# Norm and transposes of x1, block by block, inside the w_out and gate stages

## What was changed

The four norms become per-block work. `x1_block_a` (reduce, sqrt, reciprocal, scale, add x, cast) follows each block of the last w_out piece; `x1_block_b` (the transposes and their copies) follows one block behind, and the last one follows the second block of the first gate piece. The cast to bf16 is on GpSimd instead of ScalarE. `p_prep` moves from the x1 piece to the head of the third w_out piece. `x1_stats` and `x1_all` go away.

```diff
         def piece_wout(T, ws, i):
             if i == 0:
                 x_reload(T)
+            if i == 2:
+                p_prep(T)
             for b in range(NB):
...
+                if i == 3:
+                    x1_block_a(T, b)
+                    if b >= 1:
+                        x1_block_b(T, b - 1)
+            if i == 3:
+                T["_x1last"] = [lambda: x1_block_b(T, NB - 1)]
...
+        def x1_block_a(T, b):
+            ysb = [("ys", b, i_) for i_ in range(4)]
+            yt, yr = col(C_YT + b), col(C_YR + b)
+            S.add("dve", lambda e: e.reduce_sum(out=yt, in_=stt[:, C_YSSQ + 4 * b:C_YSSQ + 4 * b + 4], axis=AX.X),
+                  reads=[("st", C_YSSQ + 4 * b + j) for j in range(4)], writes=[("st", C_YT + b)])
+            S.add("dve", lambda e: e.tensor_scalar(out=yr, in0=yt, scalar1=1.0 / D, scalar2=EPS, op0=ALU.mult, op1=ALU.add),
+                  reads=[("st", C_YT + b)], writes=[("st", C_YR + b)])
+            S.add("act", lambda e: e.sqrt(out=yr, in_=yr), reads=[("st", C_YR + b)], writes=[("st", C_YR + b)])
+            S.add("dve", lambda e: e.reciprocal(out=yr, in_=yr), reads=[("st", C_YR + b)], writes=[("st", C_YR + b)])
+            S.add("dve", lambda e: e.scalar_tensor_tensor(out=ys[:, b, :], in0=ys[:, b, :], scalar=yr, in1=postg[:, :],
+                                                          op0=ALU.mult, op1=ALU.mult),
+                  reads=ysb + [("st", C_YR + b), "postg"], writes=ysb)
+            S.add("dve", lambda e: e.tensor_tensor(out=ys[:, b, :], in0=ys[:, b, :], in1=xrl[b], op=ALU.add),
+                  reads=ysb + [("xrl", b)] + (["RB"] if b < 3 else [("hb", 0), ("hb", 1)]), writes=ysb)
+            S.add("pool", lambda e: e.tensor_copy(out=x1b[:, b % 2, :], in_=ys[:, b, :]), reads=ysb, writes=[("x1b", b % 2)])
+
+        def x1_block_b(T, b):
+            for half in range(2):
+                k = bank()
+                def f_tr(e, half=half, k=k, b=b):
+                    for c in range(8):
+                        ins = e.transpose(...)       # as before
+                S.add("pe", f_tr, reads=[("x1b", b % 2), "ident"], writes=[("ps", k)])
+                pr, pw = phase("GU", ("x", id(T)))
+                def f_cp(...): ...                   # as before
+                S.add("act", f_cp, reads=[("ps", k)] + pr, writes=[("x1T", b, half)] + pw)
...
         def piece_pg(T, ws, wps, i):
...
                 gidx = i * NB + b
+                if gidx == 1 and T.get("_x1last"):
+                    T["_x1last"].pop(0)()
...
             def p_x1(ws, T=T, ti=ti):
                 T["_wps"][0] = load_wpe(0)
-                p_prep(T)
-                x1_stats(T)
-                x1_all(T)
+
                 T["_s0next"] = stage0(tiles[ti + 1], as_list=True) if ti + 1 < len(tiles) else []
```

More of the change, by code:

```diff
@@ L751, in x_reload @@
                           writes=[("xrl", b), ("hb", 0), ("hb", 1)], dma_key=("xrl", b))
[L753 to L786, removed]
@@ new lines, in x1_block_b, with f_cp @@
+        def x1_block_b(T, b):
[3 more added lines that the diff above has]
+                    for c in range(8):
+                        ins = e.transpose(out=psb[k][:, c * 128:(c + 1) * 128],
+                                          in_=x1b[:, b % 2, (half * 8 + c) * 128:(half * 8 + c + 1) * 128],
+                                          identity=ident[:, :])
+                    return ins
+                S.add("pe", f_tr, reads=[("x1b", b % 2), "ident"], writes=[("ps", k)])
+                pr, pw = phase("GU", ("x", id(T)))
+                def f_cp(e, k=k, half=half, b=b):
+                    o = x1T[:, half * 8:half * 8 + 8, b * 128:(b + 1) * 128]
+                    i_ = psb[k][:, :].rearrange("p (c t) -> p c t", c=8)
+                    return e.copy(out=o, in_=i_)
+                S.add("act", f_cp, reads=[("ps", k)] + pr, writes=[("x1T", b, half)] + pw)
```

## The computation

```python
y = jnp.concatenate([a, m], axis=-1) @ w_out
x = x + rms_norm(y, post_g)                       # "x1"
x = x + jax.nn.sigmoid(x @ w_pg) * (p @ w_pe)     # the gate; p has 256 columns
```

## The kernel as it stood

| | before |
|---|---|
| time, median of 2 runs | 5891.71 us (5887.16 to 5896.25) |
| the profiled execution | 5888.54 us, span 5887.0 us (core 3) |
| PE busy | 5019.5 us, 85% |
| DVE busy | 2182.1 us, 37% |
| ACT busy | 2593.3 us, 44% |
| POOL busy | 555.3 us, 9% |
| chain that ended last | PE 74%, DMA 8%, DVE 7%, ACT 5%, issue 5% |

### Its profile

The page is one execution under the profiler, slowest core; times in us unless marked ns, Lnnn a source line. Parts: engine busy times, 40 slices in busy tenths (PEclk is TensorE's granted clock), DMA queues, the critical chain, the costliest instruction groups (busy, mean ns, idle before and its releaser), DMA issues.

```text
span 5887.0 us, 72209 instructions; the slowest of 8 cores (5863.3 to 5887.0 us)
## 1 busy us (share of the span) xinstructions
PE 5019.5 (85%) x25306; PEld 2385.3 (41%) x25306; DVE 2182.1 (37%) x3641; ACT 2593.3 (44%) x3688; POOL 555.3 (9%) x710
## 2 busy tenths in 40 slices
PE   1423799898989989898998989899998989899898
PEld 0101344444444444444444444444444444444443
DVE  1112434343343434334344433334343433424342
ACT  2223344545444454544444464443445454444543
POOL 0000011010101101010100102010110101011010
PEclk8766899899999999899998999999999989999999
DMA  6666544435444453544444443444444354444433
GB/s 170 223 212 221 199 172 161 173 142 185 158 167 176 157 185 129 188 158 164 183 163 172 158 177 147 173 174 174 161 158 184 137 185 158 167 184 154 185 139 147
DMA packets 157443, 1003.60 MB, mean 170 GB/s; under 512 B 16544, under 2 KB 37280, under 8 KB 90144
## 3 DMA queue, kind: packets, MB, share of 16 engines
q1 hardware_dynamic: 157088, 998.97, 46.5%
HBM read 890.92 MB, written 108.00 MB: 170 GB/s over the span
## 4 chain that ended last, share of the span: by engine, by line
PE 74%; DMA 8%; DVE 7%; ACT 5%; issue 5%; SPq 1%; DVEq 0%; ACTq 0%
PE ps L490 22%; PE ps L479 19%; PE ps L718 16%; PE ps L825 10%; DVE sb_ys L757 3%; DMA sb_ys<-w_out 2%; DMA sb_ys<-w_in 2%; DMA sb_ys<-w_pg 2%; PE ps L656 1%; PE ps L650 1%; PE ps L628 1%; DVE sb_ys L760 1%; PE ps L831 1%; DMA sb_XH<-xb 1%; ACT L839 1%
## 5 line engine op out<-in xcount | busy, mean ns | idle before, releaser
L490 PE MATMUL ps<-sb_RB,sb_wr 128*128 128x512 bf16 x6144 | 1379.7, 381 | 39.0 <-ACT sb_XH L577 27.5
L479 PE MATMUL ps<-sb_wr,sb_RB 128*128 128x512 bf16 x5536 | 1241.1, 382 | 44.2 <-ACT sb_XH L577 28.3
L825 PE MATMUL ps<-sb_wr,sb_GU 128*128 128x512 bf16 x4096 | 957.8, 388 | 61.7 <-ACT sb_NN L839 61.6
L718 PE MATMUL ps<-sb_wr,sb_XH 128*128 128x512 bf16 x4096 | 916.6, 387 | 58.9 <-DVE sb_XH L704 58.7
L490 PEld LDWEIGHTS ps<-sb_RB,sb_wr 128*128 128x128 bf16 x6144 | 603.3, 98 | 772.6 <-issue 54.3
L479 PEld LDWEIGHTS ps<-sb_wr,sb_RB 128*128 128x128 bf16 x5536 | 534.8, 98 | 652.3 <-issue 61.6
L718 PEld LDWEIGHTS ps<-sb_wr,sb_XH 128*128 128x128 bf16 x4096 | 406.2, 100 | 564.2 <-issue 103.1
L825 PEld LDWEIGHTS ps<-sb_wr,sb_GU 128*128 128x128 bf16 x4096 | 403.0, 100 | 558.4 <-issue 124.5
L724 ACT COPY sb_ys<-ps 128x512 f32<-128x512 f32 x256 | 150.1, 586 | 710.9 <-PE ps L718 710.9
L670 DVE RECIPROCAL sb_Rr<-sb_Rr 128x512 f32<-128x512 f32 x128 | 429.1, 3353 | 13.2
L841 DVE TENSOR_TENSOR sb_NN<-ps,sb_NN 128x512 f32<-128x512 f32 x256 | 176.0, 687 | 614.9 <-ACT sb_NN L839 592.4
(11 more groups left out here) (98 smaller groups left out, 4791.9 us busy)
## 6 DMA issues: line engine op xcount, KB each, us to landing
sb_wr<-win_s SPq DMA_DIRECT2D x165, 2048.0 KB, 7.8
sb_wr<-wout_s SPq DMA_DIRECT2D x64, 2048.0 KB, 7.8
sb_wr<-wpg_s SPq DMA_DIRECT2D x64, 2048.0 KB, 8.3
sb_XH<-xa SPq DMA_DIRECT2D x46, 1024.0 KB, 10.1
sb_ys<-w_in SPq DMA_DIRECT2D x44, 1024.0 KB, 10.1
sb_XH<-xb SPq DMA_DIRECT2D x44, 1024.0 KB, 9.9
ya<-sb_ys SPq DMA_DIRECT2D x32, 1024.0 KB, 7.2
yb<-sb_ys SPq DMA_DIRECT2D x32, 1024.0 KB, 5.1
```

What stands on the lines that cost most here:

```text
L479: ins = e.matmul(psum[k][:, 0:ncols], lhsT=hT[:, kc, slot * 128:(slot + 1) * 128], rhs=wr[:, ws, kc * 512 + c0:kc * 512 + c0 + ncols], sta ...
L490: ins = e.matmul(psum[k][:, :], lhsT=wr[:, ws, kc * 512 + cg * 128:kc * 512 + (cg + 1) * 128], rhs=hT[:, kc, hl * 128:hl * 128 + 512], sta ...
L718: ins = e.matmul(psum[k][:, :], lhsT=amT[:, fc, b * 128:(b + 1) * 128], rhs=wr[:, ws, fc * 512:(fc + 1) * 512], start=(fc == 0), stop=(fc ...
L825: ins = e.matmul(psum[kA][:, :], lhsT=x1T[:, kc, b * 128:(b + 1) * 128], rhs=wr[:, ws, kc * 512:(kc + 1) * 512], start=(kc == 0), stop=(kc ...
```

## On the chip

Change in run time: +3.0%.

The kernel became slower: ratio 1.0301 to the kernel before, 95% interval 1.0268 to 1.0334. Here and in the experiments, ratios and times leave out the executions in which one die ran at a lower clock; where only such a one was profiled, a core of the other die is read. The execution in the profile after took 6056.09 us, span 6054.5 us (core 1), against 5888.54 and 5887.0 before.

What follows compares the result with a forecast made beforehand. TensorE, busy 85% of the span, was taken as the bound. Per tile, 6.5 to 12 us gained against 13.4 lost made it +1.4 to +7 us slower, 22 to 110 over 16 tiles: 5,965 us, range 5,900 to 6,040.

Steps and rivals of the forecast that it cites:

- the new place of p's preparation: Head of the third w_out piece: TensorE waits out p's load and cast, losing 13.4 us per tile with transposes and restart.
- cold restart: After TensorE's wait for p in the third w_out piece: 2 us per tile lost because the engine is cold.
- The gain from the norm under the w_out matmuls: Last w_out piece: the norm of block b runs under the next block's matmuls, gaining 6.5 to 12 us per tile.
- the chain of a block: Last w_out piece: the norm of one block takes about 11 us, while a block of matmuls lasts 3.45 us.
- The stretch from the end of block 0 to the first gate matmul: Last w_out piece into the gate: 26 to 30 us where it was 37.3.
- with the last transposes moved behind, 6.5 to 12 us per tile are gained: Last w_out piece into the gate: this gain, its size depending on how much clock the waits cost.
- The strongest case named for the other side: Around w_out: p lands early and shorter waits cost no clock, 12 us won against 8 lost: 5,830 us.

## Afterwards

### Why the prediction was wrong

The prediction said 5,965 us with a range of 5,900 to 6,040, slower by 1.2%; the measured ratio is 1.030, about 6,060 us. The direction was right, the size was not.

**The main cause of the slowdown is the new place of p's preparation.** The transposes of p stand first in TensorE's queue for the third w_out piece, while p's load is issued only when that piece begins, behind the 2 MB load of weights. TensorE waits 10.8 us per tile for it (172.6 us in all) and restarts at half clock. With this preparation alone moved there in the kernel before, the time went from 5888.54 to 6110.17 us; with it moved behind the four blocks of the same piece in the changed kernel, its load issued at the same moment, 6056.09 came down to 5841.98 us. Both come to 13 to 14 us per tile. The prediction put 13.4 us on this term, from 10 of load, 1 of cast, 0.5 of transposes and 2 of cold restart (which add up to 13.5), and the w_out stage fell by 13.6 us when it was taken out.

**The gain from the norm under the w_out matmuls was right too.** The prediction took the chain of a block (11 us) against a block of matmuls (3.45 us), and foretold waits of about 7.5, at most 1.5, and 4 to 5 us before the transposes of the first three blocks. The trace shows 7.26, 0 and 5.09. (Its three terms of 2.7, 4.9 and 2.1 make 9.7; the 11 holds also the 1.3 us between the block's copy and the reduce.) The stretch from the end of block 0 to the first gate matmul was put at 26 to 30 us and came to 28.8, where it had been 37.3. With p's transposes behind the blocks, the w_out stage took 75.71 us against 83.99 before: 8.3 us gained, of which 0.9 are the last block's transposes, which only moved to the gate. With p's transposes there and the last block's copies one gate block earlier, the same interleaving made the kernel 1.8% faster than before (ratio 0.9823, interval 0.9777 to 0.9868).

**The step that failed is "with the last transposes moved behind, 6.5 to 12 us per tile are gained".** It put nothing on the gate stage but, at most, the transposes themselves, about 1 us, as if work moved behind another stage fell into free time. The gate stage grew by 5.9 us per tile, 88 us over 15 tiles. In TensorE's own order the transposes of the last block are ready in time (their cast ended at 1096.4, TensorE reached them at 1101.4). In ScalarE's order, for which the prediction has no term, the copies that make them usable are queued behind the next tile's norm (a table load of 1.28 us, a square root, a pass of 2.00 us) and a sigmoid with another table load. The gate's fourth block therefore waited 2.84 us, and its 16 matmuls took 5.30 us instead of 3.62. With these copies placed one gate block earlier, ahead of that work, 3.7 of the 5.9 us went and the kernel took 6003.09 us. Of the other 2.2 us the transposes themselves are 0.9 and a longer wait for the sigmoid about 0.4 (67.5 us in all against 61.6 in the kernel before). The rest was not isolated by a run; it lies in time at half clock: the mean granted clock of the gate stage was 0.971 before and 0.954 in this kernel.

The sum then closes. In the w_out stage 83.99 became 89.27 us, +5.3 per tile, which with the measured terms is +13.6 for p and -8.3 for the norm. The prediction's terms for this stage were +13.4 and about -7 to -11. Adding the gate's +5.9 gives 11.1 us per tile and, less 4 us in the first tile's w_in stage, 168 us in all; without the 5 us per tile that the prediction did not see in the gate it would have been about 95 us, inside the range.

**The clock.** The prediction charged 2 us for a cold restart, taken from the first gate matmuls before (5.67 against 3.45 us). The 3.45 is the distance from one block to the next, and the like of 5.67 is 3.62, so the base was 0.2 us too high for that tile; and the tile was a dear one, for up to the next matmul this block took 5.5 us there and 4.5 in the mean of the 16 tiles. After the wait for p the granted clock was 0.51 (half clock, 1.2 GHz) for 4.6 us and 1.00 behind that. The first block's copy came 5.95 us after its first matmul (1043.31 to 1049.26), in a warm block 3.70 (1081.30 to 1085.00): 2.2 us, and with p's transposes at 1.01 instead of 0.61 us, 2.6. That the clock gate which goes by the engine's activity passes half or all of the pulses and no share between is what the Trainium skill states in "TensorE: Matmul & The Clock Gate", Part 1; the rows at 0.50 to 0.53 and at 1.00 agree, those above 0.50 holding a little of both.

**The strongest case named for the other side**, that p lands early and the shorter waits cost no clock, did not come: from the issue of p's load to its cast it took 8.6 to 8.7 us, whether p's transposes stood ahead of the blocks or behind them.

### What to carry to other kernels

Where each engine runs in order, an item put at the head of a stage is paid in full unless its inputs are ready when the stage before ends: place the consumer far enough behind the issue of its load to cover it, here four blocks of matmuls (13.8 us) for a load and cast of 9.7 us. When work is moved under another stage, walk the order of every engine it touches, and not only of the one that is the bottleneck; here copies of 1.9 us, queued on ScalarE behind 5.7 us of other work (1101.4 to 1107.1), stopped TensorE as surely as a missing load. A change that bundles a gain and a loss is worth taking apart before it is given up: here its main idea was worth 1.8%, and a load and a copy in the wrong place hid it.

### What the runs showed of the hardware

Short waits can cost clock beyond their own length, and the length alone does not tell. In the gate stage of the change each of the 15 waits for the last block's copies (2.84 to 3.60 us) was followed by 16 matmuls that took 4.8 to 5.1 us up to the next group instead of 3.45, so 1.3 to 1.7 us were lost on top. Its 43 waits for the sigmoid of 2.78 us and less lost nothing, and the four of 2.98 to 3.92 us lost 1.7. In the kernel before, a wait of 2.14 us in the same stage lost 1.65 and one of 2.89 nothing; of the 16 waits of 3.5 to 4.0 us before the first w_out matmuls one, of 3.72 us, kept the clock at 1.00 (3.46 us for the 16), and the others took 3.7 to 6.4 us. The timeline of the change for one that cost nothing:

```profile
1134.76 3.61 PE L823 MATMUL ps<-sb_wr,sb_GU 128*128 128x512 bf16 x16 [2.53 <-ACT sb_NN L837]
```

VectorE was slower beside GpSimd's cast. The scaling of x1 (two inputs from SBUF, 128x2048 float32) takes 2.35 us alone, and 3.18 us when it starts while the cast (1071.66 to 1073.55) is under way: it began at 1072.52, 1.03 us before the cast ended, and took 0.83 us longer; in block 3 it began 1.09 us before the end of the cast and took 3.24 us, 0.89 longer. So it lost nearly the whole overlap. The Trainium skill ("SBUF — State Buffer", SBUF: two separate sides) says that an operation of VectorE with two inputs in SBUF and one of GpSimd that reads SBUF hold a shared pair of ports exclusively, the later one waiting for the earlier; these rows agree with it. In the tile shown it happened on two blocks of four; over the execution this operation took 26 us more on VectorE (176.6 against 150.2). No run took it out by itself. In the tile shown it cost TensorE nothing: the transposes of the two blocks, 1 and 3, found their casts done.
